# Latent value products moved into the loop of the differential attention, with one output bank

## The edit

The two uv items leave the latent stage and form a list of their own. Their 12 tile products (2 halves by 6 tiles), each of two steps over k, are done in attention "b": 24 steps, one after every 1.5 units or so, from iteration 6 to iteration 39, all into bank 5. ScalarE copies a finished tile in the iteration that follows its second step, after squaring an output and before the exponentials; GpSimd then sends it to memory. The outputs of "b" all go to bank 4, so the output product of a unit waits until that of the unit before has been squared and gated. The first step of a tile waits until the tile before has been copied. The order of the latent stage becomes uk, uq half 0, uq half 1; by the kernel's rule for deferring, the transposes of uk still follow the products of uq half 0, and those of uq half 0 the products of uq half 1.

The diff, cut to its core (the hunks after values are those of TensorE's loop, ScalarE, VectorE and GpSimd, in this order):

```diff
-    latent = [Item("uk", ...), uv[0], uq[0], uv[1], uq[1]]
+    latent = [Item("uk", ...), uq[0], uq[1]]
...
-    return first, latent, out
+    return first, uv, latent, out
...
+    VALUES_FROM, VALUES_ROUNDS = 6, 35
+    VALUE_TILES = [(start[id(vals)] + j, t) for j in range(2) for t in range(TILES + 1)]
+    VALUE_AT = {}
+    for m in range(2 * len(VALUE_TILES)):
+        VALUE_AT.setdefault(VALUES_FROM + m * VALUES_ROUNDS // (2 * len(VALUE_TILES)), []).append((m // 2, m % 2))
...
+        def out_bank(ph, n):
+            return 4 if ph == "b" else 4 + n % 2
...
-                    if n >= 2:
+                    if ph == "b" and n:
+                        pe.wait_ge(o_done[ph], n)
+                        pe.wait_ge(sqo_done, n)
+                    elif n >= 2:
                         pe.wait_ge(o_done[ph], n - 1)
-                        if ph == "b":
-                            pe.wait_ge(sqo_done, n - 1)
...
+                def value_rows(m, k):
+                    i, t = VALUE_TILES[m]
+                    c = items[i]
+                    if m and not k:
+                        pe.wait_ge(z_copied, units[VALUE_TILES[m - 1]] + 1)
+                    if t == PT:
+                        wide = c.width // 2
+                        for b in range(2):
+                            mm = pe.matmul(acc[DEC * b:DEC * b + DEC, 5, 0:wide], ckvT[:, k, t * P:t * P + DEC],
+                                           w_uv[:, k, c.col + wide * b:c.col + wide * b + wide],
+                                           start=(k == 0), stop=(k == 1))
+                    else:
+                        mm = pe.matmul(acc[:, 5, 0:c.width], ckvT[:, k, t * P:t * P + P],
+                                       w_uv[:, k, c.col:c.col + c.width], start=(k == 0), stop=(k == 1))
+                    if k:
+                        mm.then_inc(z_done, 1)
...
                     if n > lag:
                         values(n - lag - 1)
+                    if ph == "b" and n == VALUES_FROM:
+                        pe.wait_ge(ld_wu, 48)
+                    for m, k in VALUE_AT.get(n, ()) if ph == "b" else ():
+                        value_rows(m, k)
...
+                def value_out(m):
+                    i, t = VALUE_TILES[m]
+                    act.wait_ge(z_done, units[(i, t)] + 1)
+                    act.wait_ge(outz[t], 16 * out_count(i - 1, t))
...
+                        ins = act.activation(uv_tile(t), acc[:, 5, :], ACT.Copy)
+                    ins.then_inc(z_copied, 1)
...
                     if n > lag and ph == "b":
                         square_out(n - lag - 1)
+                    for m, k in VALUE_AT.get(n - 1, ()) if ph == "b" else ():
+                        if k:
+                            value_out(m)
                     if n < n_units:
                         exps(n)
...
-                    out = acc[0:rows, 4 + n % 2, 0:VB]
+                    out = acc[0:rows, out_bank(ph, n), 0:VB]
...
+                for m, k in VALUE_AT.get(n + LAG["b"], ()):
+                    if k:
+                        send(VALUE_TILES[m][0], [VALUE_TILES[m][1]])
```

More of the change, by code:

```diff
@@ L85, in plan @@
     uv = [Item("uv", "store", "w_uv", 512 * half, 512, 2, TILES + 1, "ckv", False, half) for half in range(2)]
-    latent = [Item("uk", "norm", "w_uk", 0, 512, 2, TILES + 1, "ckv", False), uv[0], uq[0], uv[1], uq[1]]
+    latent = [Item("uk", "norm", "w_uk", 0, 512, 2, TILES + 1, "ckv", False), uq[0], uq[1]]
     out = [Item("out", "residual", "w_out", 512 * half, 512, 8, TILES, "act", True, half) for half in range(2)]
-    return first, latent, out
+    return first, uv, latent, out
 def number(keys):
@@ L96, in trunk @@
 def trunk(nc, a, o):
-    first, latent, outp = plan()
-    phases = [first, latent, outp]
+    first, vals, latent, outp = plan()
+    phases = [first, vals, latent, outp]
     items = [c for ph in phases for c in ph]
@@ L152, in trunk @@
     tgroups += [("attn_b", n, 0) for n in range(H * TILES)]
-    last_uq = len(first) + len(latent) - 1
+    last_uq = start[id(outp)] - 1
     tgroups += [(i, t, s) for i in range(len(first), last_uq) for t in range(items[i].tiles) for s in range(subs(i))]
@@ L1564, in values @@
                         pe.wait_ge(ld_v[hd % 2], 48 * (hd // 2 + 1) if ph == "b" else 48 * 4 + 16 * (hd // 2 + 1))
-                    if n >= 2:
+                    if ph == "b" and n:
+                        pe.wait_ge(o_done[ph], n)
+                        pe.wait_ge(sqo_done, n)
+                    elif n >= 2:
                         pe.wait_ge(o_done[ph], n - 1)
-                        if ph == "b":
-                            pe.wait_ge(sqo_done, n - 1)
                     kt_ = key_tiles(t)
                     for j, (slot, nk, _) in enumerate(kt_):
-                        mm = pe.matmul(acc[0:ROWS[t], 4 + n % 2, 0:VB], prT[0:nk, n % 2, j, 0:ROWS[t]],
+                        mm = pe.matmul(acc[0:ROWS[t], out_bank(ph, n), 0:VB], prT[0:nk, n % 2, j, 0:ROWS[t]],
                                        vh[0:nk, hd % 2, slot, :], start=(j == 0), stop=(j == len(kt_) - 1))
                     mm.then_inc(pv_done[ph], 1)
+                def value_rows(m, k):
[14 more added lines that the diff above has]
+                        mm.then_inc(z_done, 1)
                 n_units = H * TILES
@@ L1607, in _ @@
             pe.wait_ge(z_copied, units[(start[id(outp)] - 1, TILES - 1)] + 1)
-            pe.wait_ge(t_copied, copied[(last_uq - 2, TILES - 1, 0)] + 1)
+            pe.wait_ge(t_copied, copied[(last_uq - 1, TILES - 1, 0)] + 1)
             pe.wait_ge(ld_mask, 16 * 2 * PT)
@@ L1824, in square_out @@
                     act.wait_ge(comb_done[ph], n + 1)
-                    act.activation(sq[0:rows, 0:VB], acc[0:rows, 4 + n % 2, 0:VB], ACT.Square,
+                    act.activation(sq[0:rows, 0:VB], acc[0:rows, out_bank(ph, n), 0:VB], ACT.Square,
                                    scale=rsum[0:rows, 2 * (n % RSUM):2 * (n % RSUM) + 1], accum_out=ss_o[0:rows, t * H + hd:t * H + hd + 1]).then_inc(sqo_done, 1)
+                def value_out(m):
+                    i, t = VALUE_TILES[m]
+                    act.wait_ge(z_done, units[(i, t)] + 1)
+                    act.wait_ge(outz[t], 16 * out_count(i - 1, t))
+                    if t == PT:
+                        wide = items[i].width // 2
+                        for b in range(2):
+                            ins = act.activation(uv_tile(t)[0:DEC, wide * b:wide * b + wide],
+                                                 acc[DEC * b:DEC * b + DEC, 5, 0:wide], ACT.Copy)
+                    else:
+                        ins = act.activation(uv_tile(t), acc[:, 5, :], ACT.Copy)
+                    ins.then_inc(z_copied, 1)
                 def copy_queries(t):
@@ L2320, in factors, with send @@
                     pool.wait_ge(rstd_done, y_norm[(i, t)] + 1)
-            def send(i):
+            def send(i, tiles=None):
                 c = items[i]
@@ L2326, in send @@
                     return
-                for t in range(c.tiles):
+                for t in tiles or range(c.tiles):
                     if c.kind == "norm":
```

## The computation

```python
# latent attention (A)
q   = (_rms(q_lat, g) @ w_uq)                       # per head: 64 + 32 columns, normed, part rotated
ckv = _rms(c_kv, g_kv_lat)                          # 256 wide
k_nope = _rms((ckv_all @ w_uk).reshape(b, -1, 8, 64), g_mla_kn)
v_a    = (ckv_all @ w_uv).reshape(b, -1, 8, 128)    # latent values
o_a = softmax(q @ k, chunk mask) @ v_a
# differential attention (B), 8 heads, two maps
att = softmax(q0 @ k0) - lam * softmax(q1 @ k1)
o_b = _rms(att @ dv, g_diff_sub) * (1 - lam_init)
merged = sigmoid(ga) * o_a + sigmoid(gb) * o_b
h = x + merged @ w_out                              # then experts and a gated embedding
```

## The kernel as it stood

| | us |
|---|---|
| median of three runs (lowest, highest) | 965.95 (964.81, 966.0) |
| the profiled execution's own time, its span | 964.49, 962.6 |
| TensorE busy over the span | 905.8 (94%) |
| 417.5 to 446.2 (uk, uv half 0, uq half 0): TensorE, VectorE, ScalarE, GpSimd busy | 28.62, 13.24, 12.53, 24.68 |
| 446.2 to 473.1 (transposes of uk, uv half 1, uq half 1): the same | 25.38, 20.32, 6.57, 14.83 |
| 473.1 to 486.0 (transposes of uq half 0, begin of attention A): the same | 9.55, 9.82, 7.49, 6.43 |
| square of one output of "b" on ScalarE, and its accumulator's read | 0.37, 0.20 |
| gating of one output of "b" on VectorE | 0.34 |
| units of "b" gated from 345 to 405 | 31 |

### Its profile

One profiled execution on the slowest core, in us unless ns is written; L12 is line 12 of the kernel. 1 busy time (PEld: TensorE's weight loads), 2 busy tenths in 40 slices (PEclk: granted clock), 3 DMA queues, 4 the chain that ended last, 5 costly groups with the idle time before them and its releaser, 6 DMA issues.

```text
span 962.6 us, 13261 instructions
## 1 busy us (share of the span) xinstructions
PE 905.8 (94%) x4633; PEld 626.1 (65%) x4633; DVE 474.3 (49%) x1160; ACT 361.5 (38%) x845; POOL 202.9 (21%) x304
## 2 busy tenths in 40 slices
PE   8999999999999989999989999989998889988998
PEld 8977878787887767655567778863332334333886
DVE  3473373736557379938798645641111211222552
ACT  4532443324343379853457533201121211232221
POOL 1232230504030134475630010010111110100100
PEclk9999999999999999999999999999999999999999
DMA  7434242322222231101412368799999999995511
GB/s 214 147 106 143 70 129 74 117 87 65 88 68 65 101 109 47 31 2 67 135 62 60 69 219 328 256 352 358 418 418 418 418 418 418 418 418 234 197 55 44
DMA packets 80086, 179.10 MB, mean 186 GB/s; under 512 B 16850, under 2 KB 32260, under 8 KB 80020
## 3 DMA queue, kind: packets, MB, share of 16 engines
q1 hardware_dynamic: 71556, 160.27, 45.9%
q0 software_dynamic: 7424, 17.98, 5.0%
q10 hardware_dynamic: 1040, 0.00, 0.1%
HBM read 163.92 MB, written 21.64 MB: 193 GB/s over the span
## 4 chain that ended last, share of the span: by engine, by line
PE 37%; DMA 13%; DVE 3%; ACT 1%; issue 1%; SPq 0%; DVEq 0%; ACTq 0%; POOLq 0%
DMA raw_e<-in_w_ei 11%; PE acc L694 6%; PE acc L828 5%; PE acc L1421 5%; PE acc L1458 4%; PE acc L710 3%; PE acc L1571 2%; PE acc L1513 2%; PE tp L1404 2%; PE acc L1532 2%; DMA raw_e<-in_w_eo 1%; PE tp L1555 1%; PE acc L1634 1%; PE tp L683 1%; PE acc L1417 1%
## 5 line engine op out<-in xcount | busy, mean ns | idle before, releaser
L1421 PE MATMUL acc<-whi,lhi 128*128 128x512 f32 (+2 forms) x432 | 168.8, 391 | 3.6 <-DVE wlo L1901 3.5
L1421 PE MATMUL acc<-whi,llo 128*128 128x512 f32 (+2 forms) x432 | 165.8, 384 | 0.0
L1421 PE MATMUL acc<-wlo,lhi 128*128 128x512 f32 (+2 forms) x432 | 165.8, 384 | 0.0
L694 PE MATMUL acc<-raw_e,xT 128*64 128x512 f32 x500 | 118.1, 604 | 17.0 <-DMA raw_e<-in_w_ei 15.4
L1677 ACT ACTIVATE whi<-raw,gcol 128x512 fp32r<-128x512 f32 (+2 forms) x96 | 61.7, 690 | 115.2 <-issue 113.1
L694 PEld LDWEIGHTS acc<-raw_e,xT 128*64 128x64 f32 x500 | 36.4, 138 | 93.5 <-issue 91.6
L1421 PEld LDWEIGHTS acc<-whi,lhi 128*128 128x128 f32 x432 | 81.3, 188 | 21.7 <-DVE wlo L1901 5.8
L1421 PEld LDWEIGHTS acc<-whi,llo 128*128 128x128 f32 x432 | 81.3, 188 | 16.6
L1421 PEld LDWEIGHTS acc<-wlo,lhi 128*128 128x128 f32 x432 | 81.4, 188 | 15.5
L1901 DVE SCALAR_TENSOR_TENSOR wlo<-raw,gcol,whi 128x512 fp32r<-128x512 f32 (+2 forms) x96 | 64.8, 716 | 47.8 <-ACT whi L1677 47.8
L2318 POOL TENSOR_TENSOR small<-small,neghalf 128x8 f32<-128x8 f32 (+2 forms) x46 | 69.0, 1500 | 3.8
(11 more groups left out here) (269 smaller groups left out, 1532.8 us busy)
## 6 DMA issues: line engine op xcount, KB each, us to landing
raw_e<-in_w_ei SPq DMA_DIRECT2D x125, 512.0 KB, 15.5
raw_e<-in_w_eo SPq DMA_DIRECT2D x64, 512.0 KB, 16.0
raw<-in_w_in SPq DMA_DIRECT2D x40, 512.0 KB, 3.5
raw<-in_w_out SPq DMA_DIRECT2D x8, 512.0 KB, 6.0
wp_raw<-in_w_ple_gate SPq DMA_DIRECT2D x8, 512.0 KB, 12.0
raw_e<-y_rows SPq DMA_DIRECT2D x4, 1024.0 KB, 8.0
va_rows<-raw POOLq DMA_DIRECT2D x12, 256.0 KB, 3.1
vh<-va_rows SPq DMA_DIRECT2D x8, 384.0 KB, 3.5
```

The source lines that it names most:

```text
L694: mm = pe.matmul(acc[rows, 0, :], xT[:, 2 * c + k, rows], tile_in(slots[2 * c + b])[:, 512 * k:512 * k + 512], start=(c == 0 and k == 0), ...
L1421: mm = pe.matmul(bank, x, W[w], start=(kk == 0 and x is hi and w == 0), stop=(kk == c.kt - 1 and x is lo))
```

## On the chip

Slower: a run takes 3.2% more time than it did.

The changed kernel takes 996.6 us (996.53 to 997.05 in four runs) against 965.98 us (also the median of four, with one more run than in the table above): 30.6 us more, a ratio of 1.0325 with a 95% interval of 1.0305 to 1.0344.

The account below looks back on a forecast made before the run. The prediction took TensorE to bound both attention "b" and the latent stage. It summed 14.5 (products) + 3.5 (copy waits) + 2 (single bank) - 3 (latent stage) = 17 us more, 983 us, between 974 and 992.

Parts of the forecast that it names:

- The side and the mechanism: Whole kernel: slower, chance 0.91, because uv products leaving the latent stage shorten it little but lengthen attention "b".
- The two terms for waits: Loop of "b": 3.5 us for waits on ScalarE's copies of tiles, about 2 us for the single output bank.
- halving the waits for the copies: First half of the schedule in "b": six waits of about 1.2 us on ScalarE, half counted, 3.5 us.
- the single bank: Outputs of "b" in one bank: about 2 us more where no product lies between two outputs.
- The products: Loop of "b": of 19.6 us of moved uv products, 14.5 us lengthen the loop.
- free time: TensorE in "b": about 5 us free in the 68 us of the 35 iterations with products.
- The latent stage: Without uv, VectorE's norms and key copies still hold the stage, which gives back about 3 us.
- TensorE idles for the rest: Latent stage: of the 19.6 us of uv products removed, about 3 us shorten it; TensorE idles otherwise.
- The strongest other side: Norms' waits shrink, latent stage gives back 19.6 us against 14.5 us in the loop: 961 us; chance of faster 0.06.

## Afterwards

### Why the prediction was wrong

**The main cause.** The change took 19.6 us of TensorE work from a stage where it was nearly free and put it into a loop where it isn't. It was nearly free because the norms of uk and uq (ScalarE's squares, VectorE's sums and products) set the length of the latent stage: with only the order changed, so that the uv products run ahead of the stage in place of between its parts, the kernel took 20.1 us more, their whole time, and from the first product of uk to the end of its norms it was 28.3 us without uv in between, against 28.5 with it. In the loop of the differential attention TensorE was busy 55.6 of 60 us; there the products and what came with them cost 30.1 us (73.0 to 103.1 us from the second gating to the last). Nothing came back on the other side: the rest up to the merged rows went from 129.9 to 131.0 us.

**The side and the mechanism were right, the size was not.** The forecast was 983 us, between 974 and 992, from 14.5 us for the products, 3.5 for waits on the copy of the tile before (ScalarE has to copy a finished tile out of its bank before the next one begins), 2 for the single output bank, less 3 in the latent stage. Measured: 996.6 us. The two terms for waits were far too small, and that of the latent stage had the wrong sign; how far the first was off isn't isolated.

**The first step that failed: halving the waits for the copies, 3.5 us forecast, 8.3 found.** The forecast saw six waits of about 1.2 us, in the half of the schedule where a tile's first step follows the last step of the tile before by one iteration, and counted half of them. The trace has exactly six, of 1.0 to 1.3 us, 6.6 us together. With an iteration left free after each tile, these waits were gone, the loop was 8.3 us shorter than in the changed kernel, and the kernel took 988.2 us. So they count in full, and a bit more. Other engines don't seem to make up for such a wait: in the body of the loop (344 to 439 us) VectorE's maxima waited 21.5 us for TensorE's scores, before the change (344 to 413 us) 0.3 us.

**The second: the single bank, 2 us forecast, 10.5 found by itself.** With the outputs in one bank, and the products left where they were, the loop took 10.5 us more and the kernel 11.2; TensorE waited 18 times, 10.4 us in all, for the gating of the output before. The forecast counted only units without a product between two outputs, and missed the end of the loop. There no scores or products are left to fill TensorE, and product, square and gating follow each other for each of the last units: the last five units take 8.2 us in place of 3.9, in the changed kernel too. How much of the other 6.2 us appears beside the products, which fill part of the waits, was not isolated; in the changed kernel the waits of this kind are 4.9 us.

**The products: 14.5 us forecast, between 11 and 18 found.** Of the 30.1 us, 8.3 go with the schedule. What is left, 21.8 us, is products and bank together: the products' share is 11.3 us if the bank costs beside them what it costs alone, and 17.5 us if it costs only the 4.3 us at the end of the loop. The forecast took 19.6 us of work less 5 us of free time. Read singly, both parts come out worse. Start to start, the 24 steps take 22.2 us in the changed loop, since a step of 512 columns takes 0.95 to 1.06 us there against 0.86 in the latent stage. And the free time was filled only in part: with an iteration left free after each tile TensorE was idle for 1.9 of 60 us in the middle of the loop, where it had been 4.5, but over the whole loop, with its longer end, for 6.1 us as before. Yet cutting 6.9 us out of the products made the loop only 4.6 us shorter, so a sum of such single terms isn't exact, and the error of this term stays open.

**The latent stage: 3 us less forecast, 1.1 us more found.** The forecast began by calling TensorE the bound of this stage too, which it isn't, but its reading of VectorE's order was right: the gain without uv is only what lies between the end of the norms and TensorE's arrival. But the forecast said "TensorE idles for the rest" and gave that idleness no price. The granted clock fell to 0.50 in three stretches (at the end of the loop, before the transposes of uk, before those of the first uq half), and the first products of uk took 8.97 us in place of 7.11, with VectorE's norms waiting behind them. The first of the three falls belongs to the single bank and not to the missing products: with the bank alone, and uv still in the latent stage, these products took 9.06 us and the stretch to the merged rows 131.9 us. With matmuls whose result nobody reads put into the three places, the clock stayed at 1.00 and the stretch fell from 131.0 to 126.6 us, 3.3 us below that before the change: the forecast 3, once the clock is paid for.

**The strongest other side did not occur.** The case for 961 us was that the latent stage would give back all 19.6 us. With the uv products run ahead of it the stage gave back nothing, and without them and with the clock held 3.3 us.

### What to carry to other kernels

Work of an engine is worth moving only out of a stretch in which that engine sets the end: a busy share of 99% doesn't say so, since here TensorE was busy 28.6 of 28.7 us and VectorE's chain beside it was just as long. Before moving, lay the other engines' chain of the stage against the time without the work, and count in the loop that receives it each wait that the new buffer rule brings, in full, and the last iterations, where nothing is left to fill it. And idle time that a change makes on TensorE has a price of its own in what follows, if the clock falls.

### What the runs showed of the hardware

The lower clock was costly though TensorE wasn't the bound of the latent stage: half of full speed at the begin of a chain of products, copies and norms delays all of it (1.7 us from the first product of uk to the end of its norms, 28.5 to 30.2). With matmuls in the gaps that kept the clock at 1.00 the merged rows were there 3.8 us earlier. The fall at the end of the loop comes with the single bank: with it alone the clock fell to 0.50 in the last units of the loop (TensorE busy 4.7 of 8.2 us), where with two banks it was 1.00 (busy 3.2 of 3.9 us). A matmul cut from 512 columns to 64 did not become eight times cheaper: a step went from 0.95 to 0.26 us, start to start, with its two weight loads unchanged at 0.19 us each.
